# Hybrid mLSTM / stick-breaking step on eight cores: queries and output gate by token-stationary products of split weights

## The chip, the cores and the metric

The kernel runs as one program on all 8 cores of a Trainium2 chip. The metric is the device time in microseconds (us) of the slowest core; lower is better.

## What is computed

The model is one layer of mLSTM with a gated, convolving FFN, shared keys and values, one layer of stick-breaking attention, a second FFN and a last RMSNorm, in float32, with D = 1024 and 8 heads. The change lies in the mLSTM layer alone:

```python
def mlstm_layer(x, g_norm, w_in, b_gates, g_out, w_out, c0, n0, m0):
    proj = rmsnorm(x, g_norm) @ w_in
    q = proj[..., :s1].reshape(B, T, H, DK).transpose(0, 2, 1, 3) * (DK ** -0.5)
    ...
    o = proj[..., s3:s4]
    ...
    h, c, n, m = mlstm_scan(q, k, v, li, lf, c0, n0, m0)
    h = h.transpose(0, 2, 1, 3)
    h = h * lax.rsqrt(jnp.mean(h * h, axis=-1, keepdims=True) + NORM_EPS)
    h = h.reshape(B, T, D_MODEL) * g_out.astype(jnp.float32) * jax.nn.sigmoid(o.astype(jnp.float32))
    out = h.astype(x.dtype) @ w_out
```

There are 512 + 64 tokens; the queries q have 8 heads of 64 columns (512 in all), the output gate o has 1024 columns.

## The kernel before

Each core holds a window of 512 tokens, four tiles of 128, and owns the last tile. Keys and values are made for all four tiles; queries, output gate, attention and both FFNs for the last tile only. No data passes between cores. The timed path is run 0 (`run_a`: mLSTM, first FFN, shared keys) and run 1 (`run_b`: attention, second FFN); the other runs of `RUNS` stand behind a flag and are not taken in the trace.

**Order of the work.** Every engine has its order written out by hand in one function per run. Weights come as blocks of 128 x 1024 floats (512 KB) in a fixed sequence: per mLSTM layer 4 for the keys, 8 for the values, 4 for the queries, 8 for the output gate, 8 for the output projection, then those of the FFN. SyncE loads them (L555) into the 13 slots of `wraw` (`NRAW`) and waits before each load until its slot's last block has been used up. `plan()` gives every PSUM result one of 8 banks in turn, in the order of the names there.

**Two kinds of product.** A *plain* block is multiplied in float32 with the weights stationary: `four_blocks` and `window_block` (L663) load 128 x 128 of the block and stream the 128 own tokens, 8 matmuls of 128 columns for each block, and the result lies by features. A *split* block is first turned into two halves of the reduced format float32r: ScalarE rounds it to `whi` (L1053), VectorE subtracts to `wlo` (L1340), in 4 slots each (`NSP`), a slot being free once its block before has been multiplied. `token_block` (L786 to L788) and the FFN then keep the tokens stationary, x being split into `xhl` in the same way, and stream 512 columns of weights: three matmuls (high x high, high x low, low x high) for each 128 rows of the weights, 6 for each block and token tile. Which blocks are split is told by `splits()`: keys, values, the FFN's up blocks and half of its down blocks. A plain block frees its `wraw` slot when it is multiplied, a split block when its low half is written.

**Around the change.** TensorE runs: values; queries (4 plain blocks from `xn`, a float32 copy of the own tile that VectorE adds up from `xhl`, L1491); the old tokens' state S (L846, 12 matmuls); scores of the own tile (L855); first half of the output gate (4 plain blocks); numerator and denominator (L868, L869); second half of the gate; the state handed out (L875); transposes of the normalised heads `hn` (L883); output projection from `hx`. The buffers `tg`, `hn`, `hx`, `qw`, `sdec` and `S` lie over `xhl`, which is dead by then. VectorE scales queries and gate by the roots of the norm (L1550, L1573), ScalarE takes the tanh (L1203), VectorE turns it into (1 + tanh) x g_out / 2 (L1578) and multiplies the transposed heads with it into `hx` (L1613).

Of the kernel before, what the change touches and what calls it, by code (L numbers as in the profile page):

```python
# [5 lines left out]
P = 128  # L6
D, KT = 1024, 8
NT, OLD = 512, 384
W = 128
# [105 lines left out]
def plan():  # L115
# [4 lines left out]
    for r, (kind, ws) in enumerate(RUNS):  # L120
# [60 lines left out]
        if kind == "A":  # L181
# [19 lines left out]
            for i in range(PAIRS):  # L201
                new("S", i)
# [51 lines left out]
def splits(kind, o):  # L254

    if kind == "A" and OFF_K <= o < OFF_Q:
        return True
    at = o - (OFF_FFN if kind == "A" else OFF_FFNB)
    return 0 <= at < len(FFN_BLOCKS) and ffn_block_splits(FFN_BLOCKS[at])
# [65 lines left out]
def build(nc, A, O):  # L325
    ctx = ExitStack()
    with ctx:
# [18 lines left out]
        rcol, rv = sb("rcol", [P, 4]), sb("rv", [P, 1])  # L346
# [26 lines left out]
        xhl = sb("xhl", [P, KT, 2, NT], F32R, stream)  # L373
# [4 lines left out]
        hsq = sb("hsq", [P, H, DV], scope=stream)  # L378
        sb("rest", [P, KT * 2 * NT - 6 * H * W - PAIRS * DA], scope=stream)
# [68 lines left out]
        xw_ready, xn_ready = sem("xw_ready"), sem("xn_ready")  # L448
# [6 lines left out]
        tanh_ready, hx_ready = sem("tanh_ready"), sem("hx_ready")  # L455
# [152 lines left out]
        def _(pe):  # L608
# [161 lines left out]
            def run_a(r, ws):  # L770
                b0, n = FIRST[r], A_NO[r]

                def token_block(b, outs, g, done, wait=None, behind=None):
# [3 lines left out]
                    for kk in range(2):  # L777
# [6 lines left out]
                        for t in range(4):  # L784
                            toks = slice(t * P, (t + 1) * P)
                            mm(outs[t], xhl[:, k, 0, toks], hi, start=(k == 0), stop=False)  # L786
                            mm(outs[t], xhl[:, k, 0, toks], lo, start=False, stop=False)  # L787
                            ins = mm(outs[t], xhl[:, k, 1, toks], hi, start=False, stop=(k == KT - 1))  # L788
# [18 lines left out]
                for k in range(KT):  # L807
                    mm(out, ghi[:, k, :], xhl[:, k, 0, :], start=(k == 0), stop=False)
                    mm(out, ghi[:, k, :], xhl[:, k, 1, :], start=False, stop=False)
                    ins = mm(out, glo[:, k, :], xhl[:, k, 0, :], start=False, stop=(k == KT - 1))  # L810
# [26 lines left out]
                pe.wait_ge(xw_ready, n + 1)  # L837
                four_blocks(b0 + OFF_Q, USE[r, "q"], xn)
                pe.wait_ge(kw_ready, 2 * n + 1)
                pe.wait_ge(ones_ready, n + 1)  # L840
                for i in range(PAIRS):
                    out = take(USE[r, "S", i])
# [7 lines left out]
                copied(pe, USE[r, "q"])  # L850
# [7 lines left out]
                four_blocks(b0 + OFF_O, USE[r, "o", 0], xn)  # L858
# [12 lines left out]
                four_blocks(b0 + OFF_O + 4, USE[r, "o", 1], xn)  # L871
# [6 lines left out]
                for j in range(2):  # L878
                    out = take(USE[r, "hT", j])
                    for c in range(4):  # L880
                        h = 4 * j + c
                        copied(pe, USE[r, "num", h // 3])
# [1142 lines left out]
```

## Time and profile before

| | us |
|---|---|
| median of 3 runs | 433.46 (433.44 to 434.23) |
| the profiled execution, its own time | 430.75 |
| its span on the slowest core (core 7) | 428.9 |
| spans of all 8 cores | 426.0 to 428.9 |
| granted TensorE clock, mean, by core | 0.988 to 0.998 |
| busy: TensorE / weight loads / VectorE / ScalarE | 412.2 / 327.7 / 271.6 / 233.2 |
| moved by DMA | 111.49 MB, 260 GB/s in the mean |

The profile is of one execution, on its slowest core. Its own time is 1.85 us above that core's span. A row of the timeline gives the start, the busy time from the first start to the last end, the engine, the line, the operation and its operands. Matmuls overlap one another, so the cost of a row of matmuls is read from its start to the start of the next row. Float32 matmuls of all kinds but the transposes appear as two records each: "x64" of L663 are 32 matmuls.

### The profile page before, as it was taken

The numbers are of one execution on the slowest core, as the hardware profiler recorded it, in microseconds if no ns is written. First come the engines' busy times: TensorE is split into PE (matmuls) and PEld (weight loads), VectorE is DVE, ScalarE is ACT, GpSimd is POOL, SyncE is SP. The second block draws the span as 40 slices with busy tenths as digits, with TensorE's granted clock in tenths as the row PEclk, the third lists the DMA queues.
The fourth block names the chain that finished last, engine by engine and source line by source line (L and its number), as shares of the span: only waits on it lengthen the run. The fifth ranks groups of instructions, "written<-read, shape, count | busy, mean of one in ns | idle before, by whom it ended". The sixth has DMA issues, their size and how long they took to land.

```text
span 428.9 us, 5956 instructions; the slowest of 8 cores (426.0 to 428.9 us)
## 1 busy us (share of the span) xinstructions
PE 412.2 (96%) x2153; PEld 327.7 (76%) x2153; DVE 271.6 (63%) x517; ACT 233.2 (54%) x384; POOL 13.1 (3%) x32
## 2 busy tenths in 40 slices
PE   5999999999999989999999999999999999999993
PEld 5776878899989867777777599866997777777761
DVE  5755656014367699999997320135648999989962
ACT  3764445030535877667776361044668577776643
POOL 3200010000000000000000100000000000000000
PEclk9799999999999999999999999999999999999998
DMA  7999447043658998999999999987579899999921
GB/s 189 311 324 301 172 127 249 5 148 102 197 189 259 278 332 270 347 327 345 339 325 338 326 300 303 348 301 242 176 248 316 291 306 323 354 336 330 272 94 55
DMA packets 32484, 111.49 MB, mean 260 GB/s; under 512 B 3864, under 2 KB 5160, under 8 KB 32448
## 3 DMA queue, kind: packets, MB, share of 16 engines
q1 hardware_dynamic: 30848, 106.25, 76.1%
q0 software_dynamic: 1600, 4.79, 3.6%
q8 instruction: 19, 0.31, 0.3%
q14 instruction: 17, 0.14, 0.1%
HBM read 109.14 MB, written 1.89 MB: 259 GB/s over the span
## 4 chain that ended last, share of the span: by engine, by line
PE 85%; DMA 5%; DVE 4%; ACT 3%; issue 1%; SPq 0%; ACTq 0%; DVEq 0%
PE banks L663 17%; PE banks L726 8%; PE banks L705 7%; PE banks L707 7%; PE banks L706 7%; PE banks L786 6%; PE banks L787 5%; PE banks L788 5%; DMA wraw<-in_down 3%; PE banks L688 3%; PE banks L728 2%; PE banks L730 2%; PE banks L715 2%; PE banks L729 2%; ACT whi L1053 2%; PE banks L901 2%
## 5 line engine op out<-in xcount | busy, mean ns | idle before, releaser
L1340 DVE TENSOR_TENSOR wlo<-wraw,whi 128x1024 fp32r<-128x1024 f32 x121 | 144.7, 1221 | 19.4 <-ACT whi L1053 16.1
L1053 ACT ACTIVATE whi<-wraw 128x1024 fp32r<-128x1024 f32 x121 | 126.4, 1052 | 41.6 <-PE banks L707 38.6
L705 PE MATMUL banks<-whi,xf 128*128 128x512 f32 x176 | 77.1, 438 | 0.4 <-DVE wlo L1340 0.4
L707 PE MATMUL banks<-whi,xf 128*128 128x512 f32 x176 | 69.7, 396 | 0.0
L706 PE MATMUL banks<-wlo,xf 128*128 128x512 f32 x176 | 69.7, 396 | 0.0
L786 PE MATMUL banks<-whi,xhl 128*128 128x512 f32 x96 | 39.8, 414 | 3.4 <-DVE wlo L1352 3.4
L705 PEld LDWEIGHTS banks<-whi,xf 128*128 128x128 f32 x176 | 33.2, 188 | 11.9 <-issue 5.1
L726 PE MATMUL banks<-wraw,hid 128*128 128x512 f32 x88 | 41.9, 593 | 0.0
L706 PEld LDWEIGHTS banks<-wlo,xf 128*128 128x128 f32 x176 | 33.2, 189 | 10.7 <-issue 3.8
L707 PEld LDWEIGHTS banks<-whi,xf 128*128 128x128 f32 x176 | 33.1, 188 | 8.1
L787 PE MATMUL banks<-wlo,xhl 128*128 128x512 f32 x96 | 38.8, 405 | 0.0
L788 PE MATMUL banks<-whi,xhl 128*128 128x512 f32 x96 | 38.8, 404 | 0.0
L663 PE MATMUL banks<-xn,wraw 128*128 128x128 f32 x256 | 29.2, 275 | 0.0
L663 PEld LDWEIGHTS banks<-xn,wraw 128*128 128x128 f32 x256 | 29.1, 192 | 0.1
L786 PEld LDWEIGHTS banks<-whi,xhl 128*128 128x128 f32 x96 | 18.6, 194 | 8.4 <-issue 3.8
L726 PEld LDWEIGHTS banks<-wraw,hid 128*128 128x128 f32 x88 | 15.3, 190 | 9.7 <-issue 9.1
L787 PEld LDWEIGHTS banks<-wlo,xhl 128*128 128x128 f32 x96 | 18.7, 195 | 4.7 <-issue 0.2
L788 PEld LDWEIGHTS banks<-whi,xhl 128*128 128x128 f32 x96 | 18.6, 194 | 4.7
L1104 ACT ACTIVATE gel<-acc,par 128x128 f32<-128x128 f32 x44 | 15.0, 389 | 12.5 <-DVE acc L1420 12.5
L728 PE MATMUL banks<-whi,hb 128*128 128x512 f32 x44 | 19.9, 451 | 1.2 <-DVE wlo L1340 0.7
L1114 ACT ACTIVATE tok<-banks,rstd 128x512 f32<-128x512 f32 x22 | 15.1, 685 | 5.6 <-PE banks L707 5.5
L730 PE MATMUL banks<-whi,hb 128*128 128x512 f32 x44 | 17.6, 399 | 0.0
(228 smaller groups left out, 539.1 us busy)
## 6 DMA issues: line engine op xcount, KB each, us to landing
wraw<-in_up SPq DMA_DIRECT2D x88, 512.0 KB, 8.1
wraw<-in_down SPq DMA_DIRECT2D x44, 512.0 KB, 10.3
wraw<-in_wv SPq DMA_DIRECT2D x8, 512.0 KB, 22.3
wraw<-in_wo SPq DMA_DIRECT2D x8, 512.0 KB, 4.8
wraw<-in_wout SPq DMA_DIRECT2D x8, 512.0 KB, 4.4
wraw<-in_wka SPq DMA_DIRECT2D x8, 512.0 KB, 11.7
wraw<-in_wqb SPq DMA_DIRECT2D x8, 512.0 KB, 11.5
wraw<-in_wva SPq DMA_DIRECT2D x8, 512.0 KB, 10.1
```

The lines of the kernel that those rows point to most:

```text
L663: ins = mm(out, wraw[:, b % NRAW, k * P:(k + 1) * P], src[:, k0 + k, :], start=(first and k == 0), stop=(last and k == n - 1))
L705: mm(out, xf[:, i, 0, :], hi, start=(i == 0), stop=False)
L706: mm(out, xf[:, i, 0, :], lo, start=False, stop=False)
L707: ins = mm(out, xf[:, i, 1, :], hi, start=False, stop=(i == KT - 1))
L726: return mm(y[c], hid[:, g % 3, 1, :], wraw[:, b % NRAW, cols], start=False, stop=(f == FT - 1))
L728: mm(y[c], hb[:, g % 3, 0, :], hi, start=first, stop=False)
L730: return mm(y[c], hb[:, g % 3, 1, :], hi, start=False, stop=False)
L786: mm(outs[t], xhl[:, k, 0, toks], hi, start=(k == 0), stop=False)
L787: mm(outs[t], xhl[:, k, 0, toks], lo, start=False, stop=False)
L788: ins = mm(outs[t], xhl[:, k, 1, toks], hi, start=False, stop=(k == KT - 1))
L1053: a(whi[:, s % NSP, :], wraw[:, c % NRAW, :], ACT.Copy).then_inc(w_high, 1)
L1340: v.tensor_tensor(wlo[:, s % NSP, :], wraw[:, c % NRAW, :], fb(whi[:, s % NSP, :]), ALU.subtract).then_inc(w_split, 1)
```

## The change

The query and gate blocks become split blocks in the wide layout of the value blocks. `own_tokens` multiplies them with the last tile's halves of x stationary, 24 matmuls of 512 columns for 4 blocks in place of 32 of 128, and the result lies by tokens. `xhl` is laid out by token tile, with the last tile behind the part that the mLSTM's buffers overwrite; the copy `xn` for this use goes away. The queries are scaled by ScalarE, turned by four transposes (`queries_turned`) between the second and the third sum of S and then copied and masked by VectorE as before. The gate's tanh is taken by ScalarE straight from PSUM by tokens, and VectorE multiplies 1 + tanh into `hn` ahead of its transposes; g_out / 2 is applied behind them. The squares of the heads go to `sq`.

```diff
 for i in range(PAIRS):
+    if i == 2:
+        new("qT")
...
-if kind == "A" and OFF_K <= o < OFF_Q:
+if kind == "A" and OFF_K <= o < OFF_OUT:
...
 stream = ExitStack()
-xhl = sb("xhl", [P, KT, 2, NT], F32R, stream)
+xhl = sb("xhl", [P, 4, KT, 2, W], F32R, stream)
...
 S = sb("S", [P, PAIRS, DA], scope=stream)
-hsq = sb("hsq", [P, H, DV], scope=stream)
-sb("rest", [P, KT * 2 * NT - 6 * H * W - PAIRS * DA], scope=stream)
+sb("rest", [P, KT * 2 * NT - 5 * H * W - PAIRS * DA], scope=stream)
+hsq = sq
...
             for t in range(4):
-                toks = slice(t * P, (t + 1) * P)
-                mm(outs[t], xhl[:, k, 0, toks], hi, start=(k == 0), stop=False)
-                mm(outs[t], xhl[:, k, 0, toks], lo, start=False, stop=False)
-                ins = mm(outs[t], xhl[:, k, 1, toks], hi, start=False, stop=(k == KT - 1))
+                mm(outs[t], xhl[:, t, k, 0, :], hi, start=(k == 0), stop=False)
+                mm(outs[t], xhl[:, t, k, 0, :], lo, start=False, stop=False)
+                ins = mm(outs[t], xhl[:, t, k, 1, :], hi, start=False, stop=(k == KT - 1))
...
-    pe.wait_ge(xw_ready, n + 1)
-    four_blocks(b0 + OFF_Q, USE[r, "q"], xn)
+    def own_tokens(b, u):
+        out = take(u)
+        for g in range(4):
+            ready(b + g)
+            for kk in range(2):
+                k = 2 * g + kk
+                hi, lo = halves(b + g, slice(kk * 512, (kk + 1) * 512))
+                mm(out, xhl[:, 3, k, 0, :], hi, start=(k == 0), stop=False)
+                mm(out, xhl[:, 3, k, 0, :], lo, start=False, stop=False)
+                ins = mm(out, xhl[:, 3, k, 1, :], hi, start=False, stop=(k == KT - 1))
+            ins.then_inc(out_full if g == 3 else w_used, 1)
+    def queries_turned():
+        copied(pe, USE[r, "q"])
+        out = take(USE[r, "qT"])
+        for i in range(PAIRS):
+            ins = tr(out[:, i * W:(i + 1) * W], tg[:, i, :], ident[:, :])
+        ins.then_inc(out_full, 1)
+    own_tokens(b0 + OFF_Q, USE[r, "q"])
...
     for i in range(PAIRS):
+        if i == 2:
+            queries_turned()
...
     copied(pe, USE[r, "kf"])
-    copied(pe, USE[r, "q"])
+    copied(pe, USE[r, "qT"])
...
         ins.then_inc(out_full, 1)
-    four_blocks(b0 + OFF_O, USE[r, "o", 0], xn)
+    own_tokens(b0 + OFF_O, USE[r, "o", 0])
...
         ins.then_inc(out_full, 1)
-    four_blocks(b0 + OFF_O + 4, USE[r, "o", 1], xn)
+    own_tokens(b0 + OFF_O + 4, USE[r, "o", 1])
...
         out = take(USE[r, "hT", j])
+        pe.wait_ge(gated, 2 * n + j + 1)
...
             h = 4 * j + c
-            copied(pe, USE[r, "num", h // 3])
...
             act.wait_ge(x_loaded[m // 2], 16 * (n + 1))
-        a(xhl[:, m, 0, :], xraw[:, m, :], ACT.Copy, scale=gain[:, m:m + 1]).then_inc(x_high, 1)
+        a(xhl[:, :, m, 0, :], by_heads(xraw[:, m, :]), ACT.Copy, scale=gain[:, m:m + 1]).then_inc(x_high, 1)
...
         ins.then_inc(dec_ready, 1)
+    split_until(s0 + 16)
     stream_values(1)
+    split_until(s0 + 18)
+    u = USE[r, "q"]
+    full(act, u)
+    freed(a(tg[:, 0:PAIRS, :], by_heads(bank(u)), ACT.Copy, scale=rcol[:, 3:4]), u)
+    split_until(s0 + 23)
     def output_gate(j):
-        copied(act, USE[r, "o", j])
-        t = tg[:, 4 * j:4 * j + 4, :]
-        a(t, t, ACT.Tanh, scale=0.5).then_inc(tanh_ready, 1)
+        u = USE[r, "o", j]
+        full(act, u)
+        freed(a(tg[:, 4 * j:4 * j + 4, :], by_heads(bank(u)), ACT.Tanh, scale=rcol[:, 4:5]), u)
     output_gate(0)
+    split_until(s0 + 24)
...
     full(dve, u)
-    freed(v.tensor_copy(rcol[:, :], bank(u)[:, 0:4 * H].rearrange("p (t h) -> p t h", h=H)[:, :, 0]), u)
+    v.tensor_scalar(rcol[:, 4:5], bank(u)[:, 3 * H:3 * H + 1], 0.5, None, ALU.mult)
+    freed(v.tensor_copy(rcol[:, 0:4], bank(u)[:, 0:4 * H].rearrange("p (t h) -> p t h", h=H)[:, :, 0]), u)
...
             taps_of_cache(layer)
-    dve.wait_ge(x_split, KT * (n + 1))
-    v.tensor_tensor(xn[:, :, :], fb(xhl[:, :, 0, OLD:NT]), fb(xhl[:, :, 1, OLD:NT]), ALU.add).then_inc(xw_ready, 1)
...
         v.tensor_tensor(d, d, mask_a[:, :].unsqueeze(1).broadcast_to([P, 4, W]), ALU.add).then_inc(dec_masked, 1)
-    split_until(s0 + 12)
-    u = USE[r, "q"]
-    full(dve, u)
-    dve.wait_ge(q_cleared, 1)
-    for e in range(2):
-        part = slice(e * DK, (e + 1) * DK)
-        ins = v.scalar_tensor_tensor(out=qf[part, :, e, :], in0=by_heads(bank(u))[part, :, :], scalar=DK ** -0.5,
-                                     in1=spread_roots(PAIRS, OLD)[part, :, :], op0=ALU.mult, op1=ALU.mult)
-    freed(ins, u)
-    copied(dve, u)
-    dve.wait_ge(wb_loaded, 16 * (n + 1))
-    v.tensor_tensor(qw[:, :, :, :].rearrange("p i e n -> p (i e) n"), qf[:, :, :, :].rearrange("p i e n -> p (i e) n"),
-                    wb[:, :, :], ALU.mult).then_inc(qw_ready, 1)
-    for i in range(PAIRS):
+    split_until(s0 + 18)
+    def state_of_old(i):
...
         freed(ins, u)
+    state_of_old(0)
+    state_of_old(1)
+    u = USE[r, "qT"]
+    full(dve, u)
+    dve.wait_ge(q_cleared, 1)
+    for e in range(2):
+        part = slice(e * DK, (e + 1) * DK)
+        ins = v.tensor_scalar(qf[part, :, e, :], by_heads(bank(u))[part, :, :], DK ** -0.5, None, ALU.mult)
+    freed(ins, u)
+    copied(dve, u)
+    dve.wait_ge(wb_loaded, 16 * (n + 1))
+    v.tensor_tensor(qw[:, :, :, :].rearrange("p i e n -> p (i e) n"), qf[:, :, :, :].rearrange("p i e n -> p (i e) n"),
+                    wb[:, :, :], ALU.mult).then_inc(qw_ready, 1)
+    state_of_old(2)
+    state_of_old(3)
+    split_until(s0 + 20)
...
-    def output_gate(j):
-        u = USE[r, "o", j]
-        full(dve, u)
-        freed(v.tensor_tensor(tg[:, 4 * j:4 * j + 4, :], by_heads(bank(u)), spread_roots(4, OLD), ALU.mult), u)
-    def gate_gains(j):
-        dve.wait_ge(tanh_ready, 2 * n + j + 1)
-        for h in range(4 * j, 4 * j + 4):
-            ins = v.tensor_scalar(tg[:, h, :], tg[:, h, :], 1.0, out_half[:, h:h + 1], ALU.add, ALU.mult)
-        return own.mark(ins)
+    def gate_heads(j):
+        copied(dve, USE[r, "o", j])
+        hs = slice(4 * j, 4 * j + 4)
+        v.scalar_tensor_tensor(out=hn[:, hs, :], in0=tg[:, hs, :], scalar=1.0, in1=hn[:, hs, :], op0=ALU.add, op1=ALU.mult
+                               ).then_inc(gated, 1)
...
-    output_gate(0)
+    split_until(s0 + 24)
...
                            op1=ALU.add).then_inc(hvar_ready, 1)
-    gains = gate_gains(0)
...
                               hstat[:, 3, hs].unsqueeze(2).broadcast_to([P, len(heads), DV]), ALU.mult), u)
-    output_gate(1)
+    for j, heads in enumerate(NUM_HEADS):
+        copied(dve, USE[r, "num", j])
+    gate_heads(0)
+    gate_heads(1)
     for j in range(2):
-        if j:
-            gains = gate_gains(1)
...
         full(dve, u)
-        own.wait(gains)
-        freed(v.tensor_tensor(hx[:, 4 * j:4 * j + 4, :], by_heads(bank(u)), tg[:, 4 * j:4 * j + 4, :], ALU.mult), u)
+        freed(v.tensor_tensor(hx[:, 4 * j:4 * j + 4, :], by_heads(bank(u)),
+                              out_half[:, 4 * j:4 * j + 4].unsqueeze(2).broadcast_to([P, 4, W]), ALU.mult), u)
...
 shared = {
-"wk": wide(w_k), "wq": columns(w_q), "wo": columns(w_o), "wv": wide(w_v),
+"wk": wide(w_k), "wq": wide(w_q), "wo": wide(w_o), "wv": wide(w_v),
```

The lines left out change the layout of the gate matmuls' and VectorE's accesses to `xhl` in the same way, make `rcol` one column wider and exchange the semaphores `xw_ready` and `tanh_ready` for `gated`.

On TensorE, between the values and the second half of the output gate, before (`kwo`, `vaug` give S; `kf`, `qf` the scores):

```order
L786 MATMUL banks<-whi,xhl 128x512
L787 MATMUL banks<-wlo,xhl 128x512
L788 MATMUL banks<-whi,xhl 128x512
L663 MATMUL banks<-xn,wraw 128x128 x32
L846 MATMUL banks<-vaug,kwo 128x258 x12
L855 MATMUL banks<-qf,kf 128x256 x4
L663 MATMUL banks<-xn,wraw 128x128 x32
L868 MATMUL banks<-vaug,sdec 128x129
```

The same place with the change, from the last matmuls of the queries to the first of the gate (`tg` holds the scaled queries; 24 matmuls of L846 to L848 stand ahead of these rows, and 24 from the last three on):

```order
L846 MATMUL banks<-whi,xhl 128x512
L847 MATMUL banks<-wlo,xhl 128x512
L848 MATMUL banks<-whi,xhl 128x512
L869 MATMUL banks<-vaug,kwo 128x258 x6
L856 MATMUL banks<-ident,tg 128x128 x4
L869 MATMUL banks<-vaug,kwo 128x258 x6
L878 MATMUL banks<-qf,kf 128x256 x4
L846 MATMUL banks<-whi,xhl 128x512
L847 MATMUL banks<-wlo,xhl 128x512
L848 MATMUL banks<-whi,xhl 128x512
```

The plain products have gone, and four transposes stand in the middle of the sums S.

On ScalarE behind the exponentials of `dec`, before:

```order
L1196 ACTIVATE dec<-dec,gcol 128x128 [waits dec_masked]
L1196 ACTIVATE dec<-dec,gcol 128x128 x3
L1187 ACTIVATE vaug<-banks,rcol 128x4x128 [waits out_full] x4
L1203 ACT_TABLE_LOAD
L1203 ACTIVATE tg<-tg 128x512 [waits out_free0]
```

And with the change, with what each waits for:

```order
L1076 ACTIVATE whi<-wraw 128x1024 [waits w_used,w_loaded12]
L1076 ACTIVATE whi<-wraw 128x1024 [waits w_used,w_loaded0]
L1076 ACTIVATE whi<-wraw 128x1024 [waits w_used,w_loaded1]
L1076 ACTIVATE whi<-wraw 128x1024 [waits out_full,w_loaded2]
L1210 ACTIVATE vaug<-banks,rcol 128x4x128 [waits out_full] x4
L1076 ACTIVATE whi<-wraw 128x1024 [waits w_used,w_loaded3]
L1076 ACTIVATE whi<-wraw 128x1024 [waits w_used,w_loaded4]
L1226 ACTIVATE tg<-banks,rcol 128x512 [waits out_full]
```

Four roundings of query weights have moved ahead of the copies of the values' second half (`vaug`), two of gate weights ahead of the copy of the queries (`tg`, L1226), five behind it.

On VectorE from the same place on, before:

```order
L1550 SCALAR_TENSOR_TENSOR qf<-banks,rstd 64x4x128 x2
L1555 TENSOR_TENSOR qw<-qf,wb 128x1024
L1562 TENSOR_TENSOR S<-banks,c 64x129 x8
L1568 TENSOR_TENSOR sdec<-banks,dec 128x512 x2
```

And with the change, up to the products of the scores (`sdec`):

```order
L1370 TENSOR_TENSOR wlo<-wraw,whi 128x1024 x7
L1580 TENSOR_TENSOR S<-banks,c 64x129 x4
L1590 TENSOR_SCALAR qf<-banks 64x4x128 x2
L1594 TENSOR_TENSOR qw<-qf,wb 128x1024
L1580 TENSOR_TENSOR S<-banks,c 64x129 x4
L1370 TENSOR_TENSOR wlo<-wraw,whi 128x1024 x2
L1603 TENSOR_TENSOR sdec<-banks,dec 128x512 x2
L1370 TENSOR_TENSOR wlo<-wraw,whi 128x1024 x4
```

Seven subtractions stand ahead of the state's sums, which now enclose the queries; two more stand ahead of `sdec`.

## Rows read from the trace of the kernel before

**Rows 1.** The page: busy us, then PE and its granted clock in 40 slices.

```profile
PE 412.2 (96%) x2153; PEld 327.7 (76%) x2153; DVE 271.6 (63%) x517; ACT 233.2 (54%) x384; POOL 13.1 (3%) x32
...
PE   5999999999999989999999999999999999999993
...
PEclk9799999999999999999999999999999999999998
```

**Rows 2.** The chain that ended last: shares of the span by engine.

```profile
PE 85%; DMA 5%; DVE 4%; ACT 3%; issue 1%; SPq 0%; ACTq 0%; DVEq 0%
```

**Rows 3.** Timeline of TensorE, values to output projection: start, busy us, engine, line, operands, count.

```profile
65.17 0.39 PE L786 MATMUL banks<-whi,xhl 128*128 128x512 f32 x1
...
70.77 0.39 PE L786 MATMUL banks<-whi,xhl 128*128 128x512 f32 x1
...
87.57 7.31 PE L663 MATMUL banks<-xn,wraw 128*128 128x128 f32 x64
94.71 5.39 PE L846 MATMUL banks<-vaug,kwo 128*128 128x258 f32 x24
99.94 1.89 PE L855 MATMUL banks<-qf,kf 128*128 128x256 f32 x8
101.66 7.31 PE L663 MATMUL banks<-xn,wraw 128*128 128x128 f32 x64
...
119.53 1.91 PE L875 MATMUL banks<-vaug,kw_own 128*128 128x258 f32 x8
121.27 1.03 PE L883 MATMUL banks<-ident,hn 128*128 128x128 f32 x8
122.75 1.13 PE L663 MATMUL banks<-hx,wraw 128*128 128x128 f32 x8 [0.44 <-DVE hx L1613]
124.23 4.73 PE L663 MATMUL banks<-hx,wraw 128*128 128x128 f32 x40 [0.36 <-DVE hx L1613]
```

**Rows 4.** The page: the two steps of splitting, busy us, mean ns of one, idle before.

```profile
L1340 DVE TENSOR_TENSOR wlo<-wraw,whi 128x1024 fp32r<-128x1024 f32 x121 | 144.7, 1221 | 19.4 <-ACT whi L1053 16.1
L1053 ACT ACTIVATE whi<-wraw 128x1024 fp32r<-128x1024 f32 x121 | 126.4, 1052 | 41.6 <-PE banks L707 38.6
```

**Rows 5.** Timeline of VectorE from the queries to the output projection.

```profile
94.91 1.39 DVE L1550 SCALAR_TENSOR_TENSOR qf<-banks,rstd 64x512 f32<-64x512 f32 x2 [23.54 <-PE banks L663]
...
97.59 1.84 DVE L1562 TENSOR_TENSOR S<-banks,c 64x129 f32<-64x129 f32 x6
...
121.91 0.69 DVE L1613 TENSOR_TENSOR hx<-banks,tg 128x512 f32<-128x512 f32 x1 [1.49 <-PE banks L883]
122.52 0.86 DVE L1578 TENSOR_SCALAR tg<-tg,out_half 128x128 f32<-128x128 f32 x4
123.48 0.69 DVE L1613 TENSOR_TENSOR hx<-banks,tg 128x512 f32<-128x512 f32 x1
```

**Rows 6.** Timeline of ScalarE: second half of the values, tanh, table.

```profile
85.67 2.79 ACT L1187 ACTIVATE vaug<-banks,rcol 128x512 f32<-128x512 f32 x4 [14.38 <-PE banks L788]
...
109.73 0.63 ACT L1203 ACTIVATE tg<-tg 128x512 f32<-128x512 f32 x1 [19.97 <-DVE tg L1573]
110.38 1.28 ACT L1206 ACT_TABLE_LOAD   x1
```

**Rows 7.** Timeline of TensorE where the first FFN starts.

```profile
138.99 0.48 PE L705 MATMUL banks<-whi,xf 128*128 128x512 f32 x1
139.31 0.39 PE L706 MATMUL banks<-wlo,xf 128*128 128x512 f32 x1
```

**Rows 8.** The queue of SyncE: the loads of the first FFN's blocks.

```profile
109.00 28.36 SPq L555 DMA_DIRECT2D wraw<-in_up  x12
```

**Rows 9.** Two stretches: busy us of each engine (instructions), granted clock, DMA share, GB/s.

```profile
10.00:15.00 5.00, 5.00 (x13) 3.84 (x13) 3.69 (x6) 3.34 (x6) 0.00 (x0) 0.50 1.03 316
150.00:250.00 100.00, 97.76 (x423) 71.53 (x422) 82.21 (x153) 66.46 (x108) 2.10 (x4) 1.00 0.99 326
```

**Rows 10.** Timeline of TensorE: its first real matmul.

```profile
9.66 0.76 PE L786 MATMUL banks<-whi,xhl 128*128 128x512 f32 x1 [3.40 <-DVE wlo L1352]
```

More of the change, by code:

```diff
@@ L345, in build @@
         nr, rstd, rstd_t = sb("nr", [P, NT]), sb("rstd", [P, NT]), sb("rstd_t", [P, NT])
-        rcol, rv = sb("rcol", [P, 4]), sb("rv", [P, 1])
+        rcol, rv = sb("rcol", [P, 5]), sb("rv", [P, 1])
         qf = sb("qf", [P, PAIRS, 2, W])
@@ L447, in build @@
         x_high, x_split, rstd_ready = sem("x_high"), sem("x_split"), sem("rstd_ready")
-        xw_ready, xn_ready = sem("xw_ready"), sem("xn_ready")
+        xn_ready = sem("xn_ready")
         xf_high, xf_ready, prev_ready = sem("xf_high"), sem("xf_ready"), sem("prev_ready")
@@ L454, in build @@
         den_ready, hsq_ready, hvar_ready, inv_ready = sem("den_ready"), sem("hsq_ready"), sem("hvar_ready"), sem("inv_ready")
-        tanh_ready, hx_ready = sem("tanh_ready"), sem("hx_ready")
+        tanh_ready, gated = sem("tanh_ready"), sem("gated")
         conv_ready, gelu_ready, hid_ready = sem("conv_ready"), sem("gelu_ready"), sem("hid_ready")
@@ L807, in run_a @@
                 for k in range(KT):
-                    mm(out, ghi[:, k, :], xhl[:, k, 0, :], start=(k == 0), stop=False)
-                    mm(out, ghi[:, k, :], xhl[:, k, 1, :], start=False, stop=False)
-                    ins = mm(out, glo[:, k, :], xhl[:, k, 0, :], start=False, stop=(k == KT - 1))
+                    mm(by_heads(out), ghi[:, k, :], xhl[:, :, k, 0, :], start=(k == 0), stop=False)
+                    mm(by_heads(out), ghi[:, k, :], xhl[:, :, k, 1, :], start=False, stop=False)
+                    ins = mm(by_heads(out), glo[:, k, :], xhl[:, :, k, 0, :], start=False, stop=(k == KT - 1))
                 ins.then_inc(out_full, 1)
@@ L1465, in run_a @@
                     dve.wait_ge(x_high, KT * n + m + 1)
-                    v.scalar_tensor_tensor(out=xhl[:, m, 1, :], in0=xraw[:, m, :], scalar=gain[:, m:m + 1],
-                                           in1=fb(xhl[:, m, 0, :]), op0=ALU.mult, op1=ALU.subtract).then_inc(x_split, 1)
+                    v.scalar_tensor_tensor(out=xhl[:, :, m, 1, :], in0=by_heads(xraw[:, m, :]), scalar=gain[:, m:m + 1],
+                                           in1=fb(xhl[:, :, m, 0, :]), op0=ALU.mult, op1=ALU.subtract).then_inc(x_split, 1)
                     if r == m == 0:
```

## The prediction

> **What bounds the kernel now.** I read the page first: TensorE is busy 412.2 of 428.9 us, 9 tenths or more in nearly every slice, at full clock after the start [rows 1]. The chain that ended last is 85% TensorE, 5% DMA, 4% VectorE [rows 2]. So a microsecond taken from TensorE's own list is worth one, unless the wait behind it grows. Next the timeline of TensorE from the values to the output projection [rows 3]: from 70.77 us to the end of the transposes at 122.3 each piece starts where the last one ends. The only idle time is before the two rows of L663 that read `hx`, 0.44 and 0.36 us, both waits for VectorE. In the same stretch the other two engines are mostly empty: VectorE has waited 23.54 us when it reaches the queries [rows 5], ScalarE 14.38 us before the values' second half, and it next works on the gate at 109.73 [rows 6]. The change adds splitting there, 12 blocks at 1.052 us on ScalarE and 1.221 us on VectorE [rows 4], 12.6 and 14.7 us in all.
>
> **TensorE's list.** Queries before: 64 records (32 matmuls) of L663, from 87.57 to 94.71, 7.14 us; each half of the gate is the same piece (the first starts at 101.66) [rows 3]. After: 24 float32r matmuls of 512 columns. The same 24 matmuls with tokens stationary stand between 65.17 and 70.77 in the values, 5.60 us or 0.233 each [rows 3]. Three pieces: 3 x (7.14 - 5.60) = **-4.62 us**.
>
> The Trainium skill ("FP8 and Floating Point Precision", TensorE Precision Notes) has true float32 as four passes through the array. Counted in passes alone, three products for four would give a quarter of 7.14 three times, an estimate of -5.36 us. The rows above say less, since a short matmul of 4 x 128 columns costs 0.223 us and one of 512 float32r columns 0.233; the rows decide.
>
> Added: four transposes of the queries. The eight of `hn` take 1.03 us from the first start to the last end [rows 3], so four in a row cost half of it, **+0.52**. Upper bound: four that don't overlap at all, at about the 0.39 us of a single split matmul's whole duration [rows 3], 1.6 us. The Trainium skill ("TensorE: Matmul & The Clock Gate", Part 4: PE-mode transpose) gives about 275 ns for one in a kernel; four in a row at that would be an estimate of 1.10 us, and the row of eight shows that they overlap.
>
> TensorE now goes twice from float32 to float32r, at each half of the gate. Where the first FFN starts, the first matmul takes 0.32 us to the next start instead of 0.233 [rows 7]: **+0.18** for two. From below nothing; from above I allow the 0.48 us of that matmul's whole duration twice, some 1.0.
>
> The end of the mixing: before, the transposes start at 121.27 and the fifth matmul of the output projection (first to need the second half of `hx`) at 124.23, 2.96 us. In between stand `hx` (121.91, 0.69), four products of gate gains (122.52, 0.86) and `hx` again (123.48) [rows 5]. The gains leave this place, so the second `hx` ends 0.7 us after the first. After the change: first `hx` starts 0.64 after the transposes' start as before, ends at 1.33, matmuls start at 1.48, the fifth at 2.38 (four take 0.9), and by then `hx` has been complete since about 2.05. **-0.58**; bounds 0 and the 0.80 of both idle times.
>
> Sum: -4.62 + 0.52 + 0.18 - 0.58 = **-4.5 us**.
>
> **Is everything there in time?** I walk the new order with the same durations, on this core's clock. TensorE: queries 87.57 to 93.17, first two sums S (half of the 5.23 us from 94.71 to 99.94) to 95.8, transposes to 96.3, other sums to 98.9, scores (1.72) to 100.6, gate to 106.2, numerators (3.6) to 109.8, gate to 115.4, state (1.74) to 117.1, transposes of `hn`.
> - *Four slots of halves.* The fourth query block may be rounded only when the last value block is multiplied, 87.6; its halves are there at 89.9 and are needed at 87.57 + 4.2 = 91.8. Margin 1.9 us. The three before it have one value block of 5.6 us each.
> - *ScalarE.* Then the values' second half (2.79 us instead of at 85.67) to 91.5, needed by the third sum at 96.3; two more roundings to 93.6; the queries' copy, 0.7, to 94.3, needed at 95.8. Margin 1.5.
> - *VectorE.* Subtractions up to 95.0, two state sums (four of six in 1.84 us), then the turned queries at about 96.6 for at most 1.39 us: 98.0, needed by the scores at 98.9. **Margin 0.9**, the first tight place. Then the mask product and two state sums to 100.4, two subtractions to 102.8 (gate block three is wanted at 103.4, block four at 104.8; the third's halves are there at 101.6), `sdec` to 104.2, needed at 106.2.
> - *Second half of the gate.* ScalarE: fifth to seventh rounding as blocks are multiplied, to 106.1; table load 1.28 [rows 6], tanh 0.7, last rounding to 109.1; its low half 110.3, needed at 109.8 + 4.2 = 114.0. The squares then start near 110.7 instead of 111.68 and the inverse root is there near 113.5, before the gate ends at 115.4.
> - *Gate products.* tanh of the second half straight from PSUM, 115.6 to 116.3; VectorE's product 0.7, to 117.0; the fifth transpose wants it at 117.6. **Margin 0.6**, the second tight place. What VectorE did there before, a scaling by roots (0.69) and the gains, is gone.
> - *VectorE's copy `xn`* (1.2 us) and the roots' scaling were covered by TensorE; I cost their removal at nothing. `rcol`'s extra column and the layout of `xhl` (runs of 128 words) likewise: TensorE has 5.6 us for each key block, in which the two engines do two tiles of x and one block.
>
> If the two tight places fail, `sdec` or the transposes start late by what is missing. I allow 1 us in all.
>
> **DMA.** The loads were bound by slots before the FFN: twelve up blocks are issued in 28.36 us, one each time TensorE has finished an older block [rows 8]. Split blocks free their slots earlier, so the first five come earlier; the later ones wait for output-projection blocks as before and move with TensorE. In the first FFN DMA is 0.99 busy at 326 GB/s, but TensorE 97.76 of 100 us [rows 9], fed from 13 slots that are full when it starts. All that moves together, so I carry the gain to the end undiminished.
>
> **The rivals.**
> 1. *The gain is lost in the FFN.* If DMA is what really sets the pace from the first FFN on, starting it 4.5 us earlier buys nothing, as weights arrive when they arrive: 433.5. For it: 0.99 busy, and 5% DMA in the chain. Against it: 97.76% TensorE, loads that wait for slots, not slots for loads. Chance 0.06.
> 2. *The tight places fail.* The queries' loop (TensorE, ScalarE, TensorE, VectorE, TensorE) or the gate's comes late by 1 to 2.5 us; the gain is 2 to 3.5: 430.0 to 431.5. Chance 0.12.
> 3. *Slower: a stall that costs the clock.* In the start TensorE waited 3.40 us for a low half of weights at 9.66 us [rows 10], and over the next 5 us the granted clock was 0.50, the 1.2 GHz level, with 13 matmuls in 5 us where 21 go at 0.233 [rows 9]; afterwards it was 1.00. Should the halves of a query or gate block be as late as that, the wait costs 3.4 us, and 5 us at half the clock 2.5 more; together 5.9: 433.46 - 4.5 + 5.9 = 434.9. The sign turns where waiting and the slower stretch together cost more than 4.5 us, for instance 2.1 us of waiting beside 2.4 us lost to the clock. Against it: margins of 1.9 us and more for every half. Chance 0.07. The Trainium skill says in "TensorE: Matmul & The Clock Gate", HAM oscillation, that idle gaps between bursts put the clock back to its lower level; this start agrees.
>
> **How the numbers follow.** Against the profiled execution: 430.75 - 4.5 = 426.25 us, its span 424.4. The median of the runs is 2.71 us above that execution; I move it by the same: 433.46 - 4.5 = **429.0 us**. Chance 0.75 for this case. Its own bounds: the best is -4.62 + 0.40 - 0.80 = -5.0, 428.4; the worst -4.62 + 1.6 + 1.0 + 1.0 = -1.0, which needs every bound at once, so I reach to -2.0 with rival 2. The runs before spread by 0.8 us. Range 427.8 to 431.6, which leaves out rivals 1 and 3 and little more. Faster by over 0.2% (0.87 us, about what a measurement of this kernel tells from no change): 0.75 + 0.12 = 0.87; same: 0.06; slower: 0.07.
>
> **What would show it.** The queries and each gate half take 5.6 us in TensorE's timeline instead of 7.14; S to scores shows four transposes within 0.5 us; no idle time on TensorE from the queries to `hx`, one gap of some 0.4 us before the output projection instead of two; the first FFN starts 4.5 us sooner after the queries' start than the 51.42 us of before (138.99 in rows 7 less 87.57 in rows 3), so 46.9 us after it; the time from there to the end unchanged. Wrong: idle time before the scores (VectorE late) or before the transposes of `hn`, a granted clock under 1.00 between them, new waits for halves, or waits for loads in the FFNs.

## The result, and the profile after

The changed kernel takes 429.03 us in the median of four runs (lowest 428.31), the kernel before 433.85 us in the runs beside it (433.44 to 434.24): 4.8 us less. One run of the four was far longer (474.97), with a lower clock on one die (one half of the cores); it counts in that median and not in the ratio, which is 0.9884 with a 95% interval of 0.9855 to 0.9912, or 5.0 us less, and the median of the other three is 428.33. The prediction was 429.0 us, in a range of 427.8 to 431.6. The profiled execution took 428.33 us, 2.42 less than the one of before.

The page of the profile after is of core 6, which was the slowest of this execution; busy times, TensorE and its granted clock in 40 slices, the shares of the chain that ended last, and the two groups of splitting:

```profile
PE 408.6 (96%) x2037; PEld 320.6 (75%) x2037; DVE 283.0 (66%) x521; ACT 245.6 (58%) x397; POOL 13.1 (3%) x32
...
PE   5999999999999989999999999999999999999973
...
PEclk9899999999999999999999999999999999999988
...
PE 85%; DMA 5%; DVE 4%; ACT 3%; issue 2%; SPq 0%; ACTq 0%; DVEq 0%
...
L1370 DVE TENSOR_TENSOR wlo<-wraw,whi 128x1024 fp32r<-128x1024 f32 x133 | 158.9, 1221 | 37.8 <-ACT whi L1076 34.9
L1076 ACT ACTIVATE whi<-wraw 128x1024 fp32r<-128x1024 f32 x133 | 138.7, 1052 | 63.5 <-PE banks L709 38.2
```

TensorE is busy 3.6 us less than in [rows 1] although its list shrank by 4.8; its busy time differs by core (406.1 us on core 3 of this execution), so the starts of rows are the better measure. Splitting has 133 blocks instead of 121 [rows 4] at the same 1.221 and 1.052 us each, and the chain is still 85% TensorE [rows 2]. The timeline of TensorE on that core, beside [rows 3] and [rows 7]:

```profile
86.64 0.39 PE L846 MATMUL banks<-whi,xhl 128*128 128x512 f32 x1
...
92.24 2.77 PE L869 MATMUL banks<-vaug,kwo 128*128 128x258 f32 x12
94.85 0.60 PE L856 MATMUL banks<-ident,tg 128*128 128x128 f32 x4
95.28 2.78 PE L869 MATMUL banks<-vaug,kwo 128*128 128x258 f32 x12
97.90 1.89 PE L878 MATMUL banks<-qf,kf 128*128 128x256 f32 x8
99.44 0.59 PE L846 MATMUL banks<-whi,xhl 128*128 128x512 f32 x1
99.86 0.39 PE L847 MATMUL banks<-wlo,xhl 128*128 128x512 f32 x1
...
105.22 0.38 PE L891 MATMUL banks<-vaug,sdec 128*128 128x129 f32 x2
...
108.71 0.48 PE L846 MATMUL banks<-whi,xhl 128*128 128x512 f32 x1
...
114.40 1.91 PE L898 MATMUL banks<-vaug,kw_own 128*128 128x258 f32 x8
116.15 1.03 PE L906 MATMUL banks<-ident,hn 128*128 128x128 f32 x8
117.62 5.60 PE L665 MATMUL banks<-hx,wraw 128*128 128x128 f32 x48 [0.44 <-DVE hx L1643]
...
133.25 0.48 PE L707 MATMUL banks<-whi,xf 128*128 128x512 f32 x1
```

The queries take 86.64 to 92.24, 5.60 us; the four transposes 94.85 to 95.28, 0.43 us; from the scores (97.90) to the numerators (105.22) stand 7.32 us instead of 8.87, from there over the second gate half to the state (114.40) 9.18 instead of 10.72. One gap of 0.44 us is left before the output projection, the second has gone. The granted clock is 1.00 all through.

The same differences of starts on all 8 cores, each a mean over the cores, worked out from their timelines. The spread over the cores is 0.1 us or less in the first two columns:

| profile | first sum of S to first FFN | first FFN to the shared keys' second half | from there to the end (by core) |
|---|---|---|---|
| before | 44.28 | 136.98 | 152.55 (151.9 to 153.0) |
| before, second profile | 44.28 | 136.96 | 152.93 (151.8 to 153.5) |
| changed | 41.00 | 136.96 | 153.51 (152.0 to 156.2) |
| changed, second profile | 41.00 | 136.97 | 152.78 (152.0 to 153.7) |
| changed, third profile | 41.01 | 136.96 | 152.64 (152.0 to 154.1) |

With the queries' 1.54 us in front of the first sum, TensorE's list is 3.28 + 1.54 = 4.82 us shorter, and the middle column is the same to a few hundredths. What moves about is the two ends: the last part, and the stretch from the start to the queries, which was 85.2 to 87.6 us by core before and 85.4 to 88.4 in the changed kernel's first profile, with a mean of 86.1 to 86.8 in all five (more on it in the last section). They explain the profiled execution: from core 7 before to core 6 now the start is 0.93 us shorter (86.64 for 87.57), the list 4.8 shorter and the last part 3.3 longer (156.2 for 153.0), 2.5 less in all for the spans of 426.4 and 428.9. On core 6 the last part was the longest, and the chain shows why: a down block of the second FFN that took 15.74 us to land (14.16 us on core 7 before). The chain that ended last, in order of time:

```profile
391.34 15.74 DMA wraw<-in_down
```

And ScalarE there, with what ended its idle time, and further ahead its part of queries and gate:

```profile
92.44 0.69 ACT L1226 ACTIVATE tg<-banks,rcol 128x512 f32<-128x512 f32 x1 [0.28 <-PE banks L848]
...
114.60 0.69 ACT L1232 ACTIVATE tg<-banks,rcol 128x512 f32<-128x512 f32 x1 [0.71 <-PE banks L848]
...
404.17 1.06 ACT L1076 ACTIVATE whi<-wraw 128x1024 fp32r<-128x1024 f32 x1 [1.47 <-DMA wraw<-in_down]
407.10 1.06 ACT L1076 ACTIVATE whi<-wraw 128x1024 fp32r<-128x1024 f32 x1 [1.87 <-DMA wraw<-in_down]
```

The queries' copy ends at 93.13, 1.7 us ahead of the transposes. VectorE, same core:

```profile
87.99 1.23 DVE L1370 TENSOR_TENSOR wlo<-wraw,whi 128x1024 fp32r<-128x1024 f32 x1 [4.38 <-ACT whi L1076]
...
95.67 1.39 DVE L1590 TENSOR_SCALAR qf<-banks 64x512 f32<-64x512 f32 x2
...
115.32 0.69 DVE L1609 SCALAR_TENSOR_TENSOR hn<-tg,hn 128x512 f32<-128x512 f32 x1 [0.46 <-ACT tg L1232]
116.78 1.29 DVE L1643 TENSOR_TENSOR hx<-banks,out_half 128x512 f32<-128x512 f32 x2 [0.77 <-PE banks L906]
```

The first row is the low half of the fourth query block: it is there at 89.22 and wanted at 86.64 + 4.2 = 90.84, so 1.6 us to spare where the prediction had 1.9. The queries' two products end at 97.06 and the scores start at 97.90: 0.84 us to spare, where the prediction had 0.9. The second gate product ends at 116.01 and the transposes that want it start, half a row of eight being 0.43 as for the queries, at 116.58: 0.57 to spare, 0.6 forecast. In the queue of SyncE twelve up blocks now take 29.62 us against 28.36 [rows 8], the first five coming at the pace of the splitting. Counted from the queries' start, the first is issued at 15.35 us instead of 21.43 and the FFN's first matmul starts at 46.61 instead of 51.42 (46.9 forecast):

```profile
101.99 29.62 SPq L557 DMA_DIRECT2D wraw<-in_up  x12
```

100 us of the first FFN, as in the second of [rows 9], busy us of TensorE, weight loads, VectorE, ScalarE and the pool engine, granted clock, DMA share and GB/s:

```profile
147.30:247.30 100.00, 97.96 (x440) 72.78 (x440) 79.42 (x149) 64.92 (x104) 2.10 (x4) 1.00 0.99 319
```

### The profile page after: what moved, and what is told of

It reads as the page before. It is cut to its first block, busy times and chain, and to the rows that moved or that the text cites. A ratio compares the mean times of both kernels' runs of the same rounds, so it can differ in the third digit from the quotient of the medians.

```text
span 426.4 us, 5754 instructions; the slowest of 8 cores (421.0 to 426.4 us)
## 1 busy us (share of the span) xinstructions
PE 408.6 (96%) x2037; PEld 320.6 (75%) x2037; DVE 283.0 (66%) x521; ACT 245.6 (58%) x397; POOL 13.1 (3%) x32
## 4 chain that ended last, share of the span: by engine, by line
PE 85%; DMA 5%; DVE 4%; ACT 3%; issue 2%; SPq 0%; ACTq 0%; DVEq 0%
PE banks L665 12%; PE banks L728 8%; PE banks L707 7%; PE banks L709 7%; PE banks L708 7%; PE banks L787 5%; PE banks L789 5%; PE banks L788 5%; DMA wraw<-in_down 4%; PE banks L690 3%; PE banks L717 2%; PE banks L730 2%; PE banks L732 2%; PE banks L731 2%; ACT whi L1076 2%; PE banks L924 2%
## 5 line engine op out<-in xcount | busy, mean ns | idle before, releaser
L1370 DVE TENSOR_TENSOR wlo<-wraw,whi 128x1024 fp32r<-128x1024 f32 x133 | 158.9, 1221 | 37.8 <-ACT whi L1076 34.9
L1076 ACT ACTIVATE whi<-wraw 128x1024 fp32r<-128x1024 f32 x133 | 138.7, 1052 | 63.5 <-PE banks L709 38.2
L728 PE MATMUL banks<-wraw,hid 128*128 128x512 f32 x88 | 43.3, 611 | 0.0
L787 PE MATMUL banks<-whi,xhl 128*128 128x512 f32 x96 | 39.3, 409 | 3.2 <-DVE wlo L1382 3.2
L789 PE MATMUL banks<-whi,xhl 128*128 128x512 f32 x96 | 38.4, 400 | 0.0
L731 PE MATMUL banks<-wlo,hb 128*128 128x512 f32 x44 | 17.4, 394 | 0.0
L1290 ACT ACTIVATE za<-zc 128x256 f32<-128x256 f32 (+1 forms) x4 | 2.0, 516 | 26.4 <-DVE zc L1709 26.4
```

What stands on the lines that cost most here:

```text
L728: return mm(y[c], hid[:, g % 3, 1, :], wraw[:, b % NRAW, cols], start=False, stop=(f == FT - 1))
L787: mm(outs[t], xhl[:, t, k, 0, :], hi, start=(k == 0), stop=False)
L789: ins = mm(outs[t], xhl[:, t, k, 1, :], hi, start=False, stop=(k == KT - 1))
L1076: a(whi[:, s % NSP, :], wraw[:, c % NRAW, :], ACT.Copy).then_inc(w_high, 1)
L1370: v.tensor_tensor(wlo[:, s % NSP, :], wraw[:, c % NRAW, :], fb(whi[:, s % NSP, :]), ALU.subtract).then_inc(w_split, 1)
```

## The experiments

All were built on the changed kernel unless they say otherwise, and each was timed beside the kernel before. They ran in three groups, each on another chip: `after_again`, `gfin_early`, `turn_late` and `halves_late` with the kernel before at 430.15 us; `before_again`, `before_gfin`, `gate_plain` and `queries_plain` with it at 430.46; the last three with it at 431.20. In the second group the unedited changed kernel did not run, so its two variants are compared by what each gains on the kernel before.

### The changed kernel again

No edit.

> The changed kernel once more, for the spread of its last part and as the base of the runs beside it. In the first profile its TensorE list from the queries' start to the first FFN had shrunk by 4.8 us, the stretch from there to the shared keys' second half was unchanged (136.96 us on every core), but the stretch from there to the end was 152.0 to 156.2 us by core against 151.9 to 153.0 before, longest on the slowest core. Theory A (the list of TensorE is all of it; the long last part was chance of that execution): median 428.3 to 429.5, last part 152 to 153.5 us on most cores. Theory B (loads of the last FFN give back a part of the gain for good): last part again over 153.3 us in the mean, and the median at 429 or above.

Measured: 425.57 us (before 430.15), ratio 0.9890 [0.9869, 0.9911]. The last part was 152.0 to 153.7 us by core, 152.78 in the mean, seven cores of eight inside the 152 to 153.5 of theory A. Both expectations of the median missed, as this chip runs the kernel before in 430.15 us too; the gain beside it, 4.58 us, is that of the first chip within 0.3.

> The kernel before once more, for its last part (from the shared keys' second half to the end). Theory A (the change leaves the last part as it was, loads that come late there are chance): its mean over the cores 152.5 to 153.5 us, as in the two profiles of the changed kernel (153.5 and 152.8). Theory B (the change itself makes loads late there): 152.0 to 152.6 as in the first profile of before, with waits of ScalarE for down blocks under 2 us on every core.

Measured: 430.4 us, last part 152.93 us in the mean and 151.8 to 153.5 by core, with waits of ScalarE for one down block of 0.2 to 2.5 us. That is theory A; the part is even longer than in the changed kernel's second profile (152.78).

> The changed kernel a third time, as the base for the two beside it. The list of TensorE from the first sum of S to the first FFN 41.0 us on every core, the last part 152 to 154 us by core, with waits for down blocks on most.

Measured: 426.31 us (before 431.20), ratio 0.9890 [0.9869, 0.9911], last part 152.0 to 154.1. Five profiles, two of before and three of the changed kernel, overlap; the late blocks belong to both kernels. That the change makes none of it is as far as five profiles go: the two longest values, 156.2 and 154.2, are of the changed kernel's first profile.

### The last part: the gains' load out of the way

```diff
                     pool.dma_start(O["v"], vv[:, :]).then_inc(k_stored, 16)
+                    pool.dma_start(gfin[:, :], A["g_final"].broadcast_to([P, D])).then_inc(gfin_loaded, 16)
...
-                pool.dma_start(gfin[:, :], A["g_final"].broadcast_to([P, D])).then_inc(gfin_loaded, 16)
+                if general:
+                    pool.dma_start(gfin[:, :], A["g_final"].broadcast_to([P, D])).then_inc(gfin_loaded, 16)
```

The buffer lies where only the path that isn't taken keeps its earlier keys, so the load can come 100 us sooner.

> The changed kernel, but the 512 KB load of the final norm's gains is issued by the pool engine's queue at the start of the attention's second half, not while the last down blocks are on their way. Theory B (the last part waits for loads): those blocks land 1.0 to 1.6 us earlier, 512 KB at 330 GB/s being 1.6 us; ScalarE's waits for down blocks of 1 to 3 us go away, and the time is 1 to 2 us under the changed kernel. Theory A (list of TensorE, rigid): the time within 0.5 us of the changed kernel.

Measured: 424.93 us beside 425.57 (0.64 less); last part 152.11 us in the mean, and no wait for a down block on any core. The waits went as theory B had it, the time lies between the two theories, and the two ratios' intervals overlap (0.9849 to 0.9892 with the edit). The pool engine's queue in the changed kernel's first profile, start and length of its issue:

```profile
392.57 0.53 POOL L1859 DMA_DIRECT2D gfin<-in_g_final  x1 [103.07 <-DVE acc L1450]
```

and with the edit, second measurement:

```profile
290.44 0.53 POOL L1857 DMA_DIRECT2D gfin<-in_g_final  x1
```

At 392.57 the load is on its way together with the last down blocks, which were issued from about 391.

> The changed kernel with the early load of the final gains, again. Before, the last part was 152.1 us in the mean against 152.8 and 153.5 without it, all waits for down blocks gone, and the kernel before gained 0.7 us by the same edit. So 0.4 to 1.0 us under the changed kernel beside it. If the 0.6 us of the first time were chance, within 0.2.

Measured: 424.91 us beside 426.31, 1.4 less, ratio to the kernel before 0.9859 [0.9841, 0.9878]; last part 152.24 in the mean. That is more than the 0.4 to 1.0 expected, and not all waits are gone: core 0 waits 0.62 us and core 2 0.46 for a down block. The intervals of the two ratios still overlap (0.9869 to 0.9911 without it), but three comparisons go the same way, the third on the kernel before:

> The kernel before with the load of the final norm's gains moved ahead as in gfin_early, nothing else. If the late loads at the end belong to both kernels, it gains as much here as on the changed kernel, 0.4 to 0.8 us, and ScalarE's waits for down blocks go away; if the change made them, it gains nothing here.

Measured: 429.72 us beside 430.46, 0.74 less (0.68 less than `before_again`), last part 152.04 us, no waits for down blocks. So the late blocks are the old kernel's, and theory B falls in the form in which it would have taken the gain back. It stands in another: both kernels end in a stretch that is short of loads. The changed kernel with this edit is the fastest of all that ran.

### The place of the transposes

```diff
             for i in range(PAIRS):
-                if i == 2:
-                    new("qT")
                 new("S", i)
+            new("qT")
```

with `queries_turned()` behind the loop over S, and VectorE's four sums ahead of its work on the queries.

> The changed kernel with the four transposes of the queries behind all four sums of S, right ahead of the scores, and VectorE's work on them behind all four sums as well. My reading is that their place in the middle hides the loop over VectorE with 0.9 us to spare: then TensorE waits about 1.9 us ahead of the scores here (0.2 to reach VectorE, 0.6 of the last state sum, 1.39 of the two products, less the overlap), the scores to the first FFN being unchanged: 1.5 to 2.2 us over the changed kernel. Rival: the loop was not hidden by its place but by slack elsewhere, under 0.5 us more.

Measured: the profile has 42.95 us from the first sum to the first FFN on six cores instead of 41.00, so 1.95 more. For a time of its own it was measured again:

> The transposes behind all four sums, for a time of its own. The trace of the first look had 1.95 us more between the first sum and the first FFN on every core that could be compared, and a granted clock of 1.00 through it. So 1.6 to 2.3 us over the changed kernel beside it, if the rest stays as it is.

Measured: 427.70 us beside 426.31, 1.4 more, a little under the 1.6 to 2.3 expected. The list has its 1.95 (42.95 us again, on all 8 cores); the last part was 0.36 us shorter in the mean than in the profile beside it. TensorE of core 1, at the transposes and the scores:

```profile
98.26 0.60 PE L855 MATMUL banks<-ident,tg 128*128 128x128 f32 x4
100.58 1.96 PE L876 MATMUL banks<-qf,kf 128*128 128x256 f32 x8 [1.72 <-issue]
```

and VectorE, the last state sum and the queries:

```profile
98.46 0.59 DVE L1578 TENSOR_TENSOR S<-banks,c 64x129 f32<-64x129 f32 x2 [0.71 <-PE banks L866]
99.09 1.39 DVE L1588 TENSOR_SCALAR qf<-banks 64x512 f32<-64x512 f32 x2
```

Four transposes take 0.44 us, so the scores could start at 98.70. VectorE is busy with the state until 99.05 and with the queries until 100.48, and TensorE starts the scores at 100.58: 1.88 us lost. The row has 1.72 us of it as idle, counted from the last transpose's end; it goes by "issue" there, but VectorE's row ends right ahead of it. The granted clock stayed at 1.00 on all 8 cores from this wait to 140 us. In the first profile of this edit it did so for some 6 us behind the same wait, and then two cores went down to 0.81, which no run ties to the wait. So the place in the middle of the sums is what hides the loop.

### Halves that come late

```diff
-                split_until(s0 + 16)
                 stream_values(1)
+                split_until(s0 + 16)
```

> The changed kernel, but ScalarE rounds the four query blocks behind the copies of the values' second half. It tests the rival in which halves that come late cost a wait and the clock. ScalarE is free at 88.5 us by the clock of the profile before, the first low half is there at 90.8, so TensorE waits some 3.2 us at the queries and is then held for a little by the splitting (1.2 us of VectorE a block against 1.4 of TensorE). Theory A (a wait costs its own length only): 3.2 to 4 us over the changed kernel, granted clock 1.00. Rival (the wait drops the clock as at the start): granted clock near 0.5 for some us behind it and 5 to 7 us over the changed kernel.

Measured: 431.02 us beside 425.57, 5.45 more and as slow as the kernel before (ratio 1.0014 [0.9997, 1.0031]). Every core waited 3.07 us ahead of the queries. Core 5:

```profile
89.92 0.77 PE L846 MATMUL banks<-whi,xhl 128*128 128x512 f32 x1 [3.07 <-DVE wlo L1370]
90.49 0.63 PE L847 MATMUL banks<-wlo,xhl 128*128 128x512 f32 x1
```

Core 6:

```profile
88.11 0.47 PE L846 MATMUL banks<-whi,xhl 128*128 128x512 f32 x1 [3.07 <-DVE wlo L1370]
88.42 0.40 PE L847 MATMUL banks<-wlo,xhl 128*128 128x512 f32 x1
```

On core 5 the next matmuls start 0.43 us apart, on core 6 0.23. The stretch around it, on core 5 and then on core 6, granted clock third from the end:

```profile
86.00:97.00 11.00, 7.93 (x28) 6.08 (x27) 7.08 (x6) 7.45 (x9) 0.00 (x0) 0.84 0.54 146
```

```profile
86.00:97.00 11.00, 8.89 (x41) 7.45 (x42) 7.88 (x10) 8.26 (x9) 0.00 (x0) 1.00 0.72 210
```

Six of the eight cores fell to the lower level, 1.2 GHz (granted clock 0.84 over this stretch on five and 0.69 on one; 0.50 on core 5 from 90 to 93 us), two stayed at 1.00. From the queries' start to the first sum it took 5.67 us on core 6, 7.22 on core 5 (89.92 to 97.14) and 8.44 on core 7. So the rival's mechanism is true: a wait of 3.07 us was followed by a slower stretch worth 1.4 to 2.8 us on six cores. It didn't happen in the changed kernel, since nothing waits there. The two cores that kept their clock show the price of the wait alone, 3.1 us; on five cores it was 4.5 to 4.7 and on core 7 5.9. The 5.9 us that the prediction gave it is that of the one worst core; the time lies between, in the 5 to 7 us of the rival.

### One part of the change at a time

`gate_plain`: the gate's blocks out of `splits()`, `four_blocks(..., xn)` in the place of `own_tokens` for both halves, `xn` added up again, `split_until` shortened by the 8 blocks.

```diff
-    if kind == "A" and OFF_K <= o < OFF_OUT:
+    if kind == "A" and OFF_K <= o < OFF_O:
...
-                own_tokens(b0 + OFF_O, USE[r, "o", 0])
+                pe.wait_ge(xw_ready, n + 1)
+                four_blocks(b0 + OFF_O, USE[r, "o", 0], xn)
```

> The changed kernel with the two halves of the output gate as plain float32 products again (8 blocks, from a float32 copy of the own tile), the queries as changed. The gate's result lies by features then and is used as if by tokens, so the gate is applied to the wrong elements; no work is left out. Theory A: each half takes 7.14 instead of 5.60 us on TensorE and nothing else moves, 2.9 to 3.3 us over the changed kernel. Rival (part of the gain came from slots freed earlier or from the gate's other path over the engines): the queries' start to the first FFN longer by less or more than 3.1 us by over 0.3.

Measured: 429.60 us (428.3 to 431.5), 0.86 less than the kernel before, where the changed kernel gains 4.58 to 4.89 on the other chips: 3.7 to 4.0 more in the time. By the ratios, 0.9966 [0.9939, 0.9992] against 0.9890 [0.9869, 0.9911], it is 3.3 us, and their intervals leave more than 1 us open either way. The list is exact: 44.09 us instead of 41.00, so 3.09 more, on all cores, inside the 2.9 to 3.3 expected. Its TensorE rows for the gate:

```profile
101.36 7.31 PE L665 MATMUL banks<-xn,wraw 128*128 128x128 f32 x64
...
112.08 7.31 PE L665 MATMUL banks<-xn,wraw 128*128 128x128 f32 x64
```

`queries_plain`: the same for the four query blocks, with the transposes, ScalarE's copy and the bank for them gone and VectorE's scaling by roots back.

```diff
-    if kind == "A" and OFF_K <= o < OFF_OUT:
+    if kind == "A" and (OFF_K <= o < OFF_Q or OFF_O <= o < OFF_OUT):
...
-                own_tokens(b0 + OFF_Q, USE[r, "q"])
+                pe.wait_ge(xw_ready, n + 1)
+                four_blocks(b0 + OFF_Q, USE[r, "q"], xn)
```

> The changed kernel with the queries as plain float32 products again, without their four transposes, the gate as changed. Theory A: 7.14 instead of 5.60 us for the product, 0.43 saved on the transposes: 1.1 us over the changed kernel (0.9 to 1.3), so the queries' part of the change is worth only that. Rival (the turned queries' loop costs more than its transposes): less than 0.6 us over it.

Measured: 427.63 us (426.8 to 428.2), 2.83 less than the kernel before, so 1.8 to 2.1 more than the changed kernel; by the ratios, 0.9918 [0.9884, 0.9952] against 0.9890, it is 1.2 us, and the intervals overlap, so the time alone does not settle it. In the trace the list from the first sum on is 40.56 us, 0.44 *less* than in the changed kernel, which is the transposes, and the queries ahead of it take 7.15:

```profile
86.81 7.31 PE L663 MATMUL banks<-xn,wraw 128*128 128x128 f32 x64
93.96 5.39 PE L866 MATMUL banks<-vaug,kwo 128*128 128x258 f32 x24
99.18 1.89 PE L875 MATMUL banks<-qf,kf 128*128 128x256 f32 x8
```

7.15 - 5.60 - 0.44 = 1.11 us by the list, as forecast. What the medians have beyond it is not in the list; the last part was 154.0 us on core 7, the slowest. The two edits together account for 3.09 + 1.11 = 4.20 of the 4.82 us. The other 0.62, at the end of the mixing, is read from starts of rows; no run took it out by itself.

## Why the prediction was right, and where it was off

**The list of TensorE** was the right view. Three products of 5.60 instead of 7.14 us: measured 1.54, 1.55 and 1.54, forecast -4.62. The count of passes in the Trainium skill ("FP8 and Floating Point Precision", TensorE Precision Notes) would have given an estimate of -5.36; the trace decides for the rows.

**Transposes**: +0.52 forecast, 0.43 in the trace and 0.44 by taking them out. Four at the 275 ns of the Trainium skill ("TensorE: Matmul & The Clock Gate", Part 4: PE-mode transpose) would be an estimate of 1.10; in a row they start 0.11 us apart.

**From float32 to float32r**, +0.18 forecast: this term was mis-sized, it costs nothing here. The scores of before and 24 split matmuls together take 1.72 + 5.60 = 7.32 us, to the hundredth what the trace has from 97.90 to 105.22; the second half's 3.57 + 5.60 = 9.17 stand beside 9.18. The prediction took the longer step behind the first matmul for a cost. Here that step is even longer (99.44 to 99.86, 0.42 us instead of 0.233), but the row of the scores ahead of it is shorter by as much (1.54 instead of 1.72): the first matmul's record starts early, and the piece as a whole is no longer.

**The end of the mixing**: -0.58 forecast, from the transposes to the first FFN 17.10 instead of 17.72 us, -0.62. The remaining gap is 0.44 us, some 0.4 forecast.

The sum came out at -4.82 against -4.5 forecast; the missing 0.3 are the 0.09 of the second term, the 0.18 of the third and 0.04 of the last. The three pairs of medians give 4.82, 4.58 and 4.89. That the median is 429.03 where 429.0 was forecast is luck: the gain was 0.3 us larger, and the base 0.4 higher (433.85 instead of 433.46).

**In time**: the two tight places had 0.84 and 0.57 us to spare for 0.9 and 0.6 forecast, and the experiment with the transposes shows what the first is worth: 1.95 us with the transposes right ahead of the scores. What the second is worth was not tried.

**DMA**: the stretch of the first FFN did not change its length, so nothing of the gain was lost where DMA is 0.99 busy, which was the first rival. What I took as rigid, the stretch to the end, isn't: it varies by core between 151.8 and 156.2 us in five profiles, with the landing of the last down blocks, in both kernels. The prediction didn't look there beyond the share of DMA in the chain. Its range was wide enough, but for the tight places and not for this.

**The rival that was slower** had the right mechanism. Its price was read from the worst core of before: 3.07 us of waiting for its 3.4, and for the clock 2.8 us on one core, 1.4 to 1.6 on five and nothing on two for its 2.5. It needs a wait at the halves that the written order avoids by 1.6 us. One line of ScalarE's order brings it on and costs 5.45 us, more than the whole gain.

## What to carry to other kernels

Where one engine's list is the chain, cost a change by the starts of consecutive rows and then walk the other engines' orders for what each new hand-over has to spare: a loop over several engines costs nothing if other work of the bound engine stands between its two ends (here 1.95 us if not). A wait of some 3 us on TensorE can cost half as much again, and on one core of eight nearly twice its length. A transfer that nobody waits for yet, issued where the last weights are on their way, can cost something at the end (0.64, 1.4 and 0.74 us in three comparisons for 512 KB here), so look for a place where no engine is about to wait for a load.

## What the runs showed of the hardware that was not expected

With the same wait of 3.07 us at the same place of the program, six cores fell to the lower clock and two did not, and of the six one lost 2.77 us and five 1.4 to 1.6. The idle 1.72 us ahead of the scores lowered the clock on none of eight. The change between float32 and float32r products cost no measurable time.

The start of the kernels has more such waits, all behind TensorE work at a granted clock of 1.00. Core 0 of the changed kernel's first profile, and core 4 of its second:

```profile
8.93 0.47 PE L787 MATMUL banks<-whi,xhl 128*128 128x512 f32 x1 [2.05 <-DVE wlo L1382]
...
10.35 0.63 PE L789 MATMUL banks<-whi,xhl 128*128 128x512 f32 x1
10.78 0.63 PE L787 MATMUL banks<-whi,xhl 128*128 128x512 f32 x1
```

```profile
9.12 0.47 PE L787 MATMUL banks<-whi,xhl 128*128 128x512 f32 x1 [2.04 <-DVE wlo L1382]
...
10.36 0.39 PE L789 MATMUL banks<-whi,xhl 128*128 128x512 f32 x1
10.60 0.39 PE L787 MATMUL banks<-whi,xhl 128*128 128x512 f32 x1
```

The first went on at 0.43 us a matmul, the second at 0.23. In the first 30 us of twelve profiles (all but the first of the late transposes) there are 64 waits of 0.5 to 1.74 us, and none was followed by matmuls 0.43 us apart; of the 63 of 1.80 to 3.83 us all but this one of 2.04 were, for some 7 matmuls on most cores and some 13 on others. The prediction read its price from core 7 of the kernel before, one of the latter; five other cores of that profile kept the full clock. What the lower clock costs at the start is open, since the cores that kept it mostly waited for halves again at 11 to 16 us.
